# Attention: P times V one unit behind the transposes of P and next to them, two filled stretches per step in place of five single blocks

## The chip, the cores and the metric

The kernel runs on one core of a Trainium2 chip. The metric is the device time of one execution in microseconds (us); lower is better. The profile is one execution taken by the hardware profiler.

## What is computed

One layer of a streaming encoder on a sequence of 1024 rows of width 1024. Half of the mixer is a gated short convolution, the other half is attention of 8 heads of 64 in chunks of 64 rows: a chunk sees itself and the 8 chunks to its left, with a learned relative bias. Then follow an output projection and a SwiGLU FFN, with RMS norms around both.

```
h = rms_norm(x, g_pre_mix)
hc, bg, cg, q, k, v = split(h @ w_in, 6)
y_conv = bg * causal_conv3(cg * hc)
scores = (q * HEAD_DIM ** -0.5) @ k.T + bias        # band of 9 chunks of 64
o = softmax(scores) @ v
y = concat(group_rms_norm(y_conv), group_rms_norm(o)) @ w_out
x = x + rms_norm(y)
x = x + rms_norm(ffn(rms_norm(x)))
```

## The kernel before

The program is written engine by engine: the order of the instructions on each engine is that of the code, and semaphores order the engines against each other. Large products are made in three passes (a high and a low part of each operand).

The attention goes over four pairs of heads (`t` from 0 to 3), and each pair over nine steps (`s` from 0 to 8). A unit `u` is one head of the pair on 128 rows, so a pair has 16 units; their scores have 1, 2, 3, 4 and then always 5 blocks of 128 keys. For a unit TensorE makes the scores S (`scores`, L641; both units of a step together), VectorE adds the bias and finds the maximum (`add_bias`), ScalarE takes the exponential (`exp`), TensorE turns P block by block (`transpose_p`, L649, called T below), ScalarE copies up to 512 columns of the turned P from PSUM to SBUF and VectorE the 128 behind them (`read_pT`), TensorE multiplies with V (`times_v`, L655, called V below; the trace has two matmuls for each of its instructions), and VectorE copies the result out (`read_o`), which ScalarE then squares (`square_o`).

T writes columns 0 to 640 of the PSUM pair `PP[2]`, V writes columns 768 to 832 of the same pair. There is one such pair for this work, and the turned P has two buffers in SBUF (`pT[u % 2]`).

Between these, TensorE works on the projection of the next pair of heads, in pieces of 6 matmuls 128x512 (`piece` and `project`, L626, called a piece below). The table `FILLS` says how many pieces stand at each place of a step. A full step of the first three pairs has five pieces at five places: S, piece, T of `u`, piece, V of `u`, piece, T of `u+1`, piece, V of `u+1`, piece. The last pair has no next pair to prepare; it has three pieces in a step (behind the first T, behind the first V and behind the second T) and from step 6 on two (behind each T).

The projections also feed the convolution of the pair. Its statistics (`conv_stats`, 16 matmuls with two columns, L738) and its turned gains (`conv_norms`, L744) are written to `PP[2]` as well, between T and V in steps 5, 7 and 8. VectorE further does the taps of the convolution (`tap`), the low parts of the weights (`low_in`, L1379) and reads half projections (`read_half`). After step 8 the next pair begins, and after the last pair the output projection (`down`, L798).

Of the kernel before, what the change touches and what calls it, by code (L numbers as in the profile page):

```python
# [48 lines left out]
def trunk_layer(nc, x, w_in, w_conv, rel_bias, g_conv_out, g_attn_out, w_out, g_pre_mix, g_post_mix,  # L49
# [55 lines left out]
    with ctx:  # L105
# [3 lines left out]
        def sem(name):  # L109
            return ctx.enter_context(nc.semaphore(name))  # L110
# [201 lines left out]
        x2_rs = sem("x2_rs")  # L312
        pool_seq = sem("pool_seq")
        conv_norm = sem("conv_norm")
        oT_psum = sem("oT_psum")
        oT_read = sem("oT_read")
        e_copied = sem("e_copied")
# [58 lines left out]
        def chunk(t, f):  # L376
# [231 lines left out]
        def _(pe):  # L608
# [65 lines left out]
            def step(t, s):  # L674
                fills = FILLS[t == LAST]
                todo = iter(range(sum(map(sum, fills[:s])), sum(map(sum, fills[:s + 1]))))

                def fill(place):
                    for _ in range(fills[s][place]):
                        piece(t, next(todo))  # L680

                if s == 0:
                    pe.wait_ge(qk_ready, t * 2 + 2)
                if s < NT:

# [5 lines left out]
                fill(0)  # L691
                if s == 0:

                    if t > 0:
# [11 lines left out]
                    return  # L706
                for h in range(2):
# [11 lines left out]
                    if t < LAST and (s, h) == STATS_AT:  # L719
                        pe.wait_ge(conv_sq, t + 1)  # L720
                        conv_stats(PP[2])
                    if t < LAST and (s, h) in NORMS_AT:
                        pe.wait_ge(conv_rs, t + 1)
                        conv_norms(PP[2], 4 * NORMS_AT.index((s, h)), 4)
                    times_v(u)
                    fill(2 + 2 * h)

            def transpose_o(t, pair):

# [224 lines left out]
        def _(act):  # L954
# [104 lines left out]
            def step(t, s):  # L1059
                u = 2 * (s - 1)  # L1060
                more = t < LAST
                if s == 0:
# [5 lines left out]
                    if more:  # L1068
                        read_half(t, 0, 0)
                    return  # L1070
                if s < NT:
                    exp(t, 2 * s)
                read_pT(t, u)
                if s < NT:
                    exp(t, 2 * s + 1)

                if more and s == 1:
                    read_half(t, 0, 1)
                if more and s == 6:
                    read_half(t, 3, 1)  # L1080
                if more and s == 7:
                    spread_conv(t)
                if s == (3 if more else 3):
                    high_in(t, 3 if more else 2)
                if more and s == 5:
                    high_in(t, 4)
                if more and s == 8:
# [5 lines left out]
                square_o(t, u)  # L1093

                if not more and s == 1:
                    read_half(t, 0, 0)
                if more and s == 5:
                    read_half(t, 3, 0)
                if more and s == 8:
                    high_in(t, 6)  # L1100
                if not more and s == 8:
                    split_out_a(0)
                read_pT(t, u + 1)

                if not more and s == 2:
                    read_half(t, 0, 1)
                if more and s == 6:
                    high_in(t, 5)
                if more and s == 8:
                    high_k(t)  # L1110
                square_o(t, u + 1)
# [5 lines left out]
                if more and s == 6:  # L1117
                    read_half(t, 4, 0)
                if more and s == 7:
                    read_half(t, 4, 1)  # L1120
                if more and s == 8:
                    read_half(t, 5, 0)
                    read_half(t, 5, 1)
# [239 lines left out]
        def _(dve):  # L1363
# [82 lines left out]
            def read_o(t, u, at):  # L1446

                dve.wait_ge(o_psum, unit(t, u) + 1)
                if t < LAST and at == STATS_AT:
                    ts(var[:, :], PP[2][:, 0:16], 1.0 / HD, EPS, ALU.mult, ALU.add).then_inc(conv_var, 1)  # L1450
                if t < LAST and at in NORMS_AT:
                    half = 512 * NORMS_AT.index(at)
                    chain(stt(row(t, 512, half), PP[2][:, 0:512], cur[:, 3:4], row(CV, 512, half), ALU.mult, ALU.mult))
                nc.vector.tensor_copy(o_raw[:, u // 2, (u % 2) * HD:(u % 2 + 1) * HD],  # L1454
                                      PP[2][:, OUT_AT:OUT_AT + HD]).then_inc(unit_free, 1)

            def tap(n):
                if n == 0:
# [35 lines left out]
            def step(t, s):  # L1494
# [4 lines left out]
                if s == 0:  # L1499
# [6 lines left out]
                        o_finish(t, PP[2])  # L1506
                    chain(nc.vector.tensor_copy(cur[:, :], params[:, t, :]))
                    return
                if s < NT:
                    add_bias(t, 2 * s + 1)  # L1510
                if u >= 8:
                    read_pT(t, u)

                if more and s == 2:
                    read_half(t, 1, 0)
                if more and s == 3:
                    tap(0)
                    low_in(t, 3)
                if more and s == 5:
                    low_in(t, 4)  # L1520
                if more and s == 8:
                    low_q(t)
                if not more and s == 3:
                    low_in(t, 2)
# [6 lines left out]
                read_o(t, u, (s, 0))  # L1531

                if more and s == 3:
                    tap(1)
                if not more and s == 5:
                    read_half(t, 1, 1)
                if not more and s == 6:
                    tap(2)
                if more and s == 8:
                    low_in(t, 6)  # L1540
                if not more and s == 8:
                    split_out_a(0)
                if u + 1 >= 8:
                    read_pT(t, u + 1)
# [7 lines left out]
                if more and s == 8:  # L1552
                    low_k(t)
                if not more and s == 6:
                    low(OUT0 + 1, out_slot(0), 0)
                read_o(t, u + 1, (s, 1))

                if more and s == 1:
                    low_in(t, 2)
                if more and s == 2:  # L1560
# [4 lines left out]
                    read_half(t, 1, 0)  # L1565
                if not more and s == 5:
                    tap(0)
                if s == 8:

                    chain(stt(o_eps[:, :], lsum[:, :], EPS, lsum[:, :], ALU.mult, ALU.mult))  # L1570
# [81 lines left out]
                dve.wait_ge(t_lo, 2 * m + 2)  # L1652

            def conv_last_stats(_):
                dve.wait_ge(conv_stat, 1)
                ts(var[:, :], PP[3][:, 0:16], 1.0 / HD, EPS, ALU.mult, ALU.add).then_inc(conv_var, 1)

            def conv_last(_):
                dve.wait_ge(conv_norm, 1)
# [196 lines left out]
```

## Time and profile before

| | us |
|---|---|
| median of 3 runs (1225.88 to 1227.97) | 1226.23 |
| the profiled execution | 1226.69 |
| its span, first to last instruction | 1224.9 |
| TensorE busy | 1184.9 (97%) |
| VectorE busy | 630.6 (51%) |
| ScalarE busy | 452.8 (37%) |

Times within the trace are in us from the start of the span. A row of the timeline is a run of like instructions of one engine: its start, its length up to the modelled end of the last one, the operation, and in square brackets the idle time before it with what ended it. Matmuls overlap, so what a run takes from the next one is the distance between the starts of two rows, not its length.

### The profile page before, as it was taken

What the parts mean: (1) busy time and instruction counts of PE and PEld (TensorE: products, weight loads), DVE (VectorE), ACT (ScalarE), POOL (GpSimd) and SP (SyncE); (2) the same over time, 40 slices, a digit from 0 to 9 for tenths busy, and PEclk for the clock granted to TensorE, in tenths of its full rate; (3) what the DMA queues carried; (4) which work ended last, traced back from release to release, by engine and by line L of the source; (5) the groups of instructions that cost most, each with busy time, mean ns of one, the idle gap of its engine ahead of it and who ended that gap; (6) DMA issues with size and microseconds to landing.
All of it is one profiled execution on the core that took longest, in us unless ns stands there. A gap on an engine that the chain in (4) does not pass through costs nothing.

```text
span 1224.9 us, 16087 instructions
## 1 busy us (share of the span) xinstructions
PE 1184.9 (97%) x5832; PEld 979.4 (80%) x5832; DVE 630.6 (51%) x1142; ACT 452.8 (37%) x843; POOL 92.4 (8%) x116
## 2 busy tenths in 40 slices
PE   6999999999999999989999999999999999999997
PEld 5878877887886787868888888888888888888885
DVE  6334334344333545795666666666666533338336
ACT  5334433433444435663323222233223322344322
POOL 4000000000000012131000000000000020001000
PEclk8999999999999999999999999999999999999999
DMA  8211011111011042442232231222211293244421
GB/s 267 78 35 35 18 35 35 35 36 35 18 36 35 18 153 106 161 166 86 73 100 85 69 103 61 93 86 68 86 51 51 96 384 103 86 171 160 166 86 69
DMA packets 91873, 111.34 MB, mean 91 GB/s; under 512 B 3488, under 2 KB 73128, under 8 KB 91824
## 3 DMA queue, kind: packets, MB, share of 16 engines
q1 hardware_dynamic: 83488, 80.23, 20.3%
q0 software_dynamic: 7184, 26.26, 5.7%
q10 hardware_dynamic: 1152, 4.19, 0.9%
q8 instruction: 31, 0.51, 0.2%
q14 instruction: 18, 0.15, 0.0%
HBM read 93.87 MB, written 16.80 MB: 90 GB/s over the span
## 4 chain that ended last, share of the span: by engine, by line
PE 89%; DVE 5%; ACT 3%; issue 2%; POOL 1%; DMA 0%; SPq 0%; ACTq 0%; DVEq 0%; POOLq 0%
PE psum L892 31%; PE psum L798 24%; PE psum L626 23%; PE psum L655 4%; PE psum L649 2%; PE psum L641 2%; DVE ws L1379 2%; PE psum L617 1%; ACT misc L975 1%; PE psum L738 1%; ACT ws L962 1%; DVE hT L1392 1%; DMA arena<-in_g_pre_mix 0%; ACT arena L1015 0%; POOL x2rs L505 0%
## 5 line engine op out<-in xcount | busy, mean ns | idle before, releaser
L626 PE MATMUL psum<-hT,ws 128*128 128x512 f32 (+1 forms) x1368 | 349.5, 400 | 1.5 <-DVE arena L1634 1.1
L626 PEld LDWEIGHTS psum<-hT,ws 128*128 128x128 f32 x1368 | 243.8, 190 | 50.3 <-issue 3.9
L798 PE MATMUL psum<-ws,hT 128*128 128x512 f32 x1056 | 239.8, 389 | 0.4 <-DVE hT L1773 0.4
L798 PEld LDWEIGHTS psum<-ws,hT 128*128 128x128 f32 x1056 | 198.2, 188 | 41.9 <-DVE ws L1379 0.8
L892 PE MATMUL psum<-arena_r,ws 128*128 128x512 f32 x960 | 224.1, 389 | 0.0
L892 PEld LDWEIGHTS psum<-arena_r,ws 128*128 128x128 f32 x960 | 180.2, 188 | 37.4
L1379 DVE TENSOR_TENSOR ws<-raw,ws 128x1024 fp32r<-128x1024 f32 x90 | 110.0, 1223 | 161.4 <-ACT ws L1302 125.8
L892 PE MATMUL psum<-hT,ws 128*128 128x512 f32 x720 | 169.8, 389 | 0.0
L892 PEld LDWEIGHTS psum<-hT,ws 128*128 128x128 f32 x720 | 135.2, 188 | 28.0
L1726 DVE TENSOR_TENSOR misc<-misc,psum 128x512 f32<-128x512 f32 x100 | 68.7, 687 | 105.5 <-PE psum L892 105.4
L1302 ACT ACTIVATE ws<-raw 128x1024 fp32r<-128x1024 f32 x44 | 46.7, 1061 | 150.2 <-PE psum L798 135.1
L798 PE MATMUL psum<-ws 128*128 128x512 f32 x384 | 90.9, 395 | 1.1 <-DVE ws L1607 0.8
L798 PEld LDWEIGHTS psum<-ws 128*128 128x128 f32 x384 | 71.9, 190 | 16.4 <-DVE ws L1379 1.2
L1249 ACT ACTIVATE ws<-o_raw 128x512 fp32r<-128x512 f32 x40 | 25.3, 633 | 137.6 <-DVE o_raw L1704 109.5
L655 PEld LDWEIGHTS psum<-arena,misc 128*128 128x128 f32 x480 | 62.0, 191 | 12.6 <-ACT misc L1021 5.8
L655 PE MATMUL psum<-arena,misc 128*128 128x64 f32 x480 | 61.6, 270 | 4.7 <-ACT misc L1021 2.7
L1249 ACT ACTIVATE ws<-raw 128x512 fp32r<-128x512 f32 x80 | 49.8, 623 | 39.6 <-PE psum L892 39.6
L1721 DVE TENSOR_TENSOR ws<-raw,ws 128x512 fp32r<-128x512 f32 x80 | 55.2, 691 | 5.9
L1454 DVE COPY o_raw<-psum 128x64 f32<-128x64 f32 x64 | 14.3, 223 | 83.1 <-PE psum L655 82.9
L1028 ACT ACTIVATE sq_junk<-o_raw 128x64 f32<-128x64 f32 x64 | 16.4, 257 | 95.8 <-DVE o_raw L1454 95.6
L1021 ACT ACTIVATE misc<-psum 128x512 f32<-128x512 f32 (+3 forms) x64 | 32.9, 514 | 32.3 <-PE psum L649 30.5
L1015 ACT ACTIVATE arena<-arena,nmax 128x640 f32<-128x640 f32 (+2 forms) x32 | 23.0, 719 | 39.6 <-DVE nmax L1440 39.6
(155 smaller groups left out, 1021.5 us busy)
## 6 DMA issues: line engine op xcount, KB each, us to landing
raw<-in_w_ffn_in SPq DMA_DIRECT2D x44, 512.0 KB, 3.8
raw<-in_w_ffn_out SPq DMA_DIRECT2D x44, 512.0 KB, 3.3
raw<-in_w_in SPq DMA_DIRECT2D x24, 512.0 KB, 3.7
raw<-in_w_out SPq DMA_DIRECT2D x18, 512.0 KB, 3.3
arena<-in_x SPq DMA_DIRECT2D x16, 512.0 KB, 8.2
act_scratch<-arena POOLq DMA_DIRECT2D x16, 512.0 KB, 2.9
arena<-act_scratch POOLq DMA_DIRECT2D x16, 512.0 KB, 6.7
x_scratch<-arena ACTq DMA_DIRECT2D x8, 512.0 KB, 2.7
```

Source lines behind the costliest of these rows:

```text
L626: last = mm(PP[pair][:, at:end], w[wp], hT[:, hp, k, at:end], start=(k == 0 and (wp, hp) == (0, 0)), stop=(k == KT - 1 and wp == 1))
L641: last = mm(PP[h][:, at:end], q_parts[qp][heads, s * P:(s + 1) * P], k_parts[kp][heads, first * P + at - start:first * P + end - start], s ...
L649: last = tr(PP[2][:, j * P:(j + 1) * P], s_sb[u % 4][:, j * P:(j + 1) * P], ident[:, :])
L655: last = mm(PP[2][:, OUT_AT:OUT_AT + HD], pT[u % 2][:, j * P:(j + 1) * P], row(V, HD, (first + j) * P + h * HD), start=(j == 0), stop=(j = ...
L798: last = mm(pair[:, half * 512:(half + 1) * 512], ap[:, tile * P:(tile + 1) * P], ws[:, slot, wp, half * 512:(half + 1) * 512], start=(fir ...
L892: last = mm(blocks(bank), w[:, k * P:(k + 1) * P], b_operand(i, part, k), start=fresh_bank and k == 0 and w is hi and part == 0, stop=k == ...
L1021: go(pT[u % 2][:, 0:min(n, 512)], PP[2][:, 0:min(n, 512)], ACT.Copy).then_inc(pT_act, 1)
L1249: go(w_op(i)[0], w_raw[i], ACT.Copy).then_inc(w_hi, 1)
L1302: go(ws[:, ffn_slot(c), 0, :], raw[:, c % 2, :], ACT.Copy).then_inc(w_hi, 1)
L1379: tt(ws[:, slot, 1, :], raw[:, raw_slot, :], ws[:, slot, 0, :].bitcast(F32), ALU.subtract).then_inc(w_split, 1)
L1721: tt(lo, w_raw[i], hi.bitcast(F32), ALU.subtract).then_inc(w_split, 1)
L1726: tt(out, a, bank, ALU.add).then_inc(made, 1)
```

## The change

On TensorE, T of a unit is now followed at once by V of the unit before it, and the pieces stand in two stretches behind these: two and three pieces in a full step, one and two (later one and one) in the last pair. V of the last unit of a pair stands alone in step 8, ahead of the last pieces. The waits move with this: T of `u` now waits until the copies of the unit before it are made and the result two units back has been read. The statistics and gains of the convolution stand between two pieces, with semaphores of their own, and VectorE reads them in steps of its own. On ScalarE and VectorE the copies of the turned P stand ahead of the second exponential and the second bias, `read_o` and `square_o` follow one unit later, and the other tasks of a step are dealt out anew. The wait for the last `read_o` moves from ahead of the output projection to its third tile.

```diff
-        FILLS = {False: [(1, 2, 3)] + [(1, 1, 1, 1, 1)] * 7 + [(0, 1, 1, 1, 4)],
-                 True: [(1, 1, 1)] + [(0, 1, 1, 1, 0)] * 5 + [(0, 1, 0, 1, 0)] * 3}
-        STATS_AT, NORMS_AT = (5, 0), ((7, 1), (8, 0))
+        FILLS = {False: [(1, 2, 3)] + [(2, 3)] * 7 + [(2, 1, 4)],
+                 True: [(1, 1, 1)] + [(1, 2)] * 5 + [(1, 1)] * 2 + [(1, 0, 1)]}
+        CONV_AT = {(5, 0): "stats", (7, 1): 0, (8, 0): 1}
...
                 for h in range(2):
-                    u = 2 * (s - 1) + h
-                    if u == 0 and t > 0:
+                    pe.wait_ge(exp_done, unit(t, u + h) + 1)
+                    if u + h > 0:
+                        copied(t, u + h - 1)
+                        pe.wait_ge(unit_free, unit(t, u + h))
+                        conv_read(t, s, h)
+                    elif t > 0:
                         pe.wait_ge(oT_read, t)
-                    if u > 0:
-                        pe.wait_ge(unit_free, unit(t, u) + 1)
-                    pe.wait_ge(exp_done, unit(t, u) + 1)
-                    transpose_p(u)
-                    fill(1 + 2 * h)
-                    pe.wait_ge(pT_act, unit(t, u) + 1)
-                    if u >= 8:
-                        pe.wait_ge(pT_dve, t * 8 + u - 7)
...
-                    times_v(u)
-                    fill(2 + 2 * h)
+                    transpose_p(u + h)
+                    if u + h > 0:
+                        times_v(u + h - 1)
+                    conv = CONV_AT.get((s, h)) if t < LAST else None
+                    if conv is None:
+                        fill(h)
+                        continue
+                    piece(t, next(todo))
+                    copied(t, u + h)
+                    if conv == "stats":
                         pe.wait_ge(conv_sq, t + 1)
-                        conv_stats(PP[2])
+                        conv_stats(PP[2]).then_inc(conv_stat, 1)
+                    else:
                         pe.wait_ge(conv_rs, t + 1)
+                        conv_norms(PP[2], 4 * conv, 4).then_inc(conv_norm, 1)
+                    for _ in range(fills[s][h] - 1):
+                        piece(t, next(todo))
+                if s == NT:
+                    copied(t, u + 1)
+                    pe.wait_ge(unit_free, unit(t, u + 1) + 1)
+                    times_v(u + 1)
+                    fill(2)
+
+            def copied(t, u):
+
+                pe.wait_ge(pT_act, unit(t, u) + 1)
+                if u >= 8:
+                    pe.wait_ge(pT_dve, t * 8 + u - 7)
...
-            pe.wait_ge(unit_free, PAIRS * UNITS + 1)
...
+                    if p == 0 and n == 2:
+                        pe.wait_ge(unit_free, PAIRS * UNITS + 1)
```

On TensorE, a full step of the first three pairs in the order before (the rows are step 6 of the first pair; L641 is S, L649 T, L655 V and L626 the pieces):

```order
L641 MATMUL psum<-ws 128x384 x6
L641 MATMUL psum<-ws 128x256 x6
L626 MATMUL psum<-hT,ws 128x512 x6
L649 MATMUL psum<-ident,arena 128x128 x5
L626 MATMUL psum<-hT,ws 128x512 x6
L655 MATMUL psum<-arena,misc 128x64 x5
L626 MATMUL psum<-hT,ws 128x512 x6
L649 MATMUL psum<-ident,arena 128x128 x5
L626 MATMUL psum<-hT,ws 128x512 x6
L655 MATMUL psum<-arena,misc 128x64 x5
L626 MATMUL psum<-hT,ws 128x512 x6
```

And the same step now (the lines are L642, L650, L656 and L627 there):

```order
L642 MATMUL psum<-ws 128x384 x6
L642 MATMUL psum<-ws 128x256 x6
L650 MATMUL psum<-ident,arena 128x128 x5
L656 MATMUL psum<-arena,misc 128x64 x5
L627 MATMUL psum<-hT,ws 128x512 x12
L650 MATMUL psum<-ident,arena 128x128 x5
L656 MATMUL psum<-arena,misc 128x64 x5
L627 MATMUL psum<-hT,ws 128x512 x18
```

The same instructions stand in five runs of pieces before and in two now, and each V is that of the unit before.

On VectorE, step 6 of the last pair before (L1434 to L1440 are `add_bias`, L1444 `read_pT`, L1454 `read_o`, L1461 `tap`, L1379 the low part of a weight):

```order
L1434 MEMSET gate 128x1
L1436 ISA misc,omax<-psum,arena 128x640
L1436 ISA omax 128x1
L1440 TENSOR_SCALAR nmax<-omax 128x1
L1444 COPY misc<-psum 128x128
L1461 SCALAR_TENSOR_TENSOR arena<-arena,cur 128x1024
L1454 COPY o_raw<-psum 128x64
L1461 SCALAR_TENSOR_TENSOR arena<-arena,cur 128x1024
L1444 COPY misc<-psum 128x128
L1379 TENSOR_TENSOR ws<-raw,ws 128x1024
L1454 COPY o_raw<-psum 128x64
```

And now (L1460 to L1466, L1470, L1475, L1493 and L1405 are the same operations):

```order
L1475 COPY o_raw<-psum 128x64
L1470 COPY misc<-psum 128x128
L1460 MEMSET gate 128x1
L1462 ISA misc,omax<-psum,arena 128x640
L1462 ISA omax 128x1
L1466 TENSOR_SCALAR nmax<-omax 128x1
L1493 SCALAR_TENSOR_TENSOR arena<-arena,cur 128x1024
L1475 COPY o_raw<-psum 128x64
L1470 COPY misc<-psum 128x128
L1493 SCALAR_TENSOR_TENSOR arena<-arena,cur 128x1024
L1405 TENSOR_TENSOR ws<-raw,ws 128x1024
```

Each `read_o` and `read_pT` now stand together, ahead of the second bias and of the taps; the first bias of the step (not shown) is ahead of both lists.

## Rows read from the trace of the kernel before

**Rows 1.** Windows, four pairs: length; PE, PEld, DVE, ACT, POOL busy; clock; DMA.

```profile
core 0 of [0], span 1224.9 us
72.12:163.75 91.63, 90.79 (x523) 74.88 (x523) 34.19 (x100) 36.02 (x91) 5.84 (x2) 0.98 0.10 29
175.12:266.77 91.65, 90.79 (x523) 74.76 (x523) 34.12 (x100) 36.00 (x91) 5.80 (x2) 0.98 0.10 29
278.12:368.18 90.06, 89.22 (x523) 73.57 (x522) 34.12 (x100) 36.01 (x91) 5.80 (x2) 1.00 0.10 30
376.81:441.35 64.54, 58.96 (x374) 48.23 (x373) 27.27 (x94) 28.00 (x81) 0.00 (x0) 1.00 0.07 25
```

**Rows 2.** Timeline of TensorE, second pair, step 6: start, length, line.

```profile
228.97 1.15 PE L641 MATMUL psum<-ws 64*128 64x384 f32 x12
230.05 1.65 PE L626 MATMUL psum<-hT,ws 128*128 128x512 f32 x6
231.54 0.71 PE L649 MATMUL psum<-ident,arena 128*128 128x128 f32 x5
232.00 1.63 PE L626 MATMUL psum<-hT,ws 128*128 128x512 f32 x6
233.47 1.22 PE L655 MATMUL psum<-arena,misc 128*128 128x64 f32 x10
234.50 1.63 PE L626 MATMUL psum<-hT,ws 128*128 128x512 f32 x6
...
238.93 1.64 PE L626 MATMUL psum<-hT,ws 128*128 128x512 f32 x6
240.50 1.17 PE L641 MATMUL psum<-ws 64*128 64x384 f32 x12
```

**Rows 3.** Timeline of TensorE, second pair, step 8.

```profile
254.37 0.60 PE L744 MATMUL psum<-ident,arena 128*128 128x128 f32 x4
254.81 1.23 PE L655 MATMUL psum<-arena,misc 128*128 128x64 f32 x10
...
257.77 1.63 PE L626 MATMUL psum<-hT,ws 128*128 128x512 f32 x6
260.02 1.30 PE L655 MATMUL psum<-arena,misc 128*128 128x64 f32 x10 [0.62 <-DVE misc L1444]
261.13 5.71 PE L626 MATMUL psum<-hT,ws 128*128 128x512 f32 x24
```

**Rows 4.** Timeline of TensorE, second pair, step 3.

```profile
197.39 1.63 PE L626 MATMUL psum<-hT,ws 128*128 128x512 f32 x6
199.27 0.55 PE L649 MATMUL psum<-ident,misc 128*128 128x128 f32 x3 [0.24 <-DVE o_raw L1454]
```

**Rows 5.** Timeline of TensorE, second pair, step 5.

```profile
218.56 1.84 PE L738 MATMUL psum<-group,arena 128*128 128x2 f32 x16
...
221.43 2.91 PE L626 MATMUL psum<-hT,ws 128*128 128x512 f32 x6
224.13 1.01 PE L649 MATMUL psum<-ident,misc 128*128 128x128 f32 x5
```

**Rows 6.** Timeline of all engines, last pair, step 6.

```profile
417.40 0.76 PE L649 MATMUL psum<-ident,arena 128*128 128x128 f32 x5
...
417.92 1.63 PE L626 MATMUL psum<-hT,ws 128*128 128x512 f32 x6
...
420.20 1.30 PE L655 MATMUL psum<-arena,misc 128*128 128x64 f32 x10 [0.65 <-ACT misc L1021]
...
421.61 0.22 DVE L1454 COPY o_raw<-psum 128x64 f32<-128x64 f32 x1 [0.36 <-PE psum L655]
...
421.89 0.77 PE L649 MATMUL psum<-ident,arena 128*128 128x128 f32 x5 [0.39 <-DVE o_raw L1454]
```

**Rows 7.** Groups by line and form, all four pairs: busy us, mean ns of one.

```profile
L1436 DVE CUSTOM_DVE_ANT_0 misc<-psum,arena 128x640 f32<-128x640 f32 x16 | 13.2, 824 | 6.9 <-issue 6.9
...
L1444 DVE COPY misc<-psum 128x128 f32<-128x128 f32 x32 | 9.2, 287 | 24.3 <-PE psum L649 24.3
```

More of the change, by code:

```diff
@@ L314, in trunk_layer @@
         conv_norm = sem("conv_norm")
+        conv_mixed = sem("conv_mixed")
         oT_psum = sem("oT_psum")
@@ L690, in step @@
                     scores(t, s)
-                fill(0)
                 if s == 0:
+                    fill(0)
                     if t > 0:
@@ L706, in step @@
                     return
+                u = 2 * (s - 1)
                 for h in range(2):
[L708 to L716 removed]
@@ L728, in transpose_o, with conv_read @@
+            def copied(t, u):
+                pe.wait_ge(pT_act, unit(t, u) + 1)
+                if u >= 8:
+                    pe.wait_ge(pT_dve, t * 8 + u - 7)
+            def conv_read(t, s, h):
+                if t == LAST:
+                    return
+                if (s, h) == (5, 1):
+                    pe.wait_ge(conv_var, t + 1)
+                if (s, h) in ((8, 0), (8, 1)):
+                    pe.wait_ge(conv_mixed, 2 * t + 1 + h)
             def transpose_o(t, pair):
@@ L1070, in step @@
                     return
+                read_pT(t, u)
                 if s < NT:
                     exp(t, 2 * s)
[L1073 to L1080, printed above, removed]
                 if more and s == 7:
                     spread_conv(t)
-                if s == (3 if more else 3):
+                if s == 3:
                     high_in(t, 3 if more else 2)
@@ L1086, in step @@
                     high_in(t, 4)
+                if more and s == 7:
+                    read_half(t, 4, 0)
                 if more and s == 8:
@@ L1092, in step @@
                     split_out_w(1)
-                square_o(t, u)
+                if u > 0:
+                    square_o(t, u - 1)
+                read_pT(t, u + 1)
+                if s < NT:
+                    exp(t, 2 * s + 1)
+                if more and s == 1:
+                    read_half(t, 0, 1)
                 if not more and s == 1:
                     read_half(t, 0, 0)
+                if not more and s == 2:
+                    read_half(t, 0, 1)
                 if more and s == 5:
                     read_half(t, 3, 0)
+                if more and s == 6:
+                    read_half(t, 3, 1)
+                    high_in(t, 5)
                 if more and s == 8:
                     high_in(t, 6)
[L1101 to L1109, printed above, removed]
                     high_k(t)
-                square_o(t, u + 1)
+                square_o(t, u)
                 if more and s == 1:
@@ L1116, in step @@
                     square_conv(t)
-                if more and s == 6:
-                    read_half(t, 4, 0)
                 if more and s == 7:
                     read_half(t, 4, 1)
+                if not more and s == 8:
+                    split_out_a(0)
+                if s == NT:
+                    square_o(t, u + 1)
                 if more and s == 8:
@@ L1444, in read_pT, with read_o, conv_stats_read, conv_mix @@
                 nc.vector.tensor_copy(pT[u % 2][:, 512:BAND], PP[2][:, 512:BAND]).then_inc(pT_dve, 1)
-            def read_o(t, u, at):
+            def read_o(t, u):
                 dve.wait_ge(o_psum, unit(t, u) + 1)
[L1449 to L1453, printed above, removed]
                 nc.vector.tensor_copy(o_raw[:, u // 2, (u % 2) * HD:(u % 2 + 1) * HD],
                                       PP[2][:, OUT_AT:OUT_AT + HD]).then_inc(unit_free, 1)
+            def conv_stats_read(t):
+                dve.wait_ge(conv_stat, t + 1)
+                ts(var[:, :], PP[2][:, 0:16], 1.0 / HD, EPS, ALU.mult, ALU.add).then_inc(conv_var, 1)
+            def conv_mix(t, part):
+                half = 512 * part
+                dve.wait_ge(conv_norm, 2 * t + part + 1)
+                stt(row(t, 512, half), PP[2][:, 0:512], cur[:, 3:4], row(CV, 512, half), ALU.mult, ALU.mult
+                    ).then_inc(conv_mixed, 1)
             def tap(n):
@@ L1508, in step @@
                     return
+                if u > 0:
+                    read_o(t, u - 1)
+                if u >= 8:
+                    read_pT(t, u)
                 if s < NT:
                     add_bias(t, 2 * s + 1)
[L1511 to L1515, printed above, removed]
                 if more and s == 3:
@@ L1519, in step @@
                 if more and s == 5:
+                    conv_stats_read(t)
                     low_in(t, 4)
                 if more and s == 8:
+                    conv_mix(t, 1)
                     low_q(t)
@@ L1530, in step @@
                     low(OUT0 + 2, out_slot(1), 1)
-                read_o(t, u, (s, 0))
+                read_o(t, u)
+                if u + 1 >= 8:
+                    read_pT(t, u + 1)
+                if more and s == 2:
+                    read_half(t, 1, 0)
                 if more and s == 3:
@@ L1538, in step @@
                     tap(2)
+                    low(OUT0 + 1, out_slot(0), 0)
+                if more and s == 7:
+                    conv_mix(t, 0)
                 if more and s == 8:
                     low_in(t, 6)
[L1541 to L1544, printed above, removed]
+                    low_k(t)
                 if more and s == 3:
@@ L1551, in step @@
                     low_in(t, 5)
[L1552 to L1556, printed above, removed]
                 if more and s == 1:
@@ L1567, in step @@
                     tap(0)
+                if not more and s == 8:
+                    split_out_a(0)
+                if s == 8:
+                    read_o(t, u + 1)
                 if s == 8:
@@ L1654, in conv_last_stats @@
             def conv_last_stats(_):
-                dve.wait_ge(conv_stat, 1)
+                dve.wait_ge(conv_stat, PAIRS)
                 ts(var[:, :], PP[3][:, 0:16], 1.0 / HD, EPS, ALU.mult, ALU.add).then_inc(conv_var, 1)
             def conv_last(_):
-                dve.wait_ge(conv_norm, 1)
+                dve.wait_ge(conv_norm, 2 * LAST + 1)
                 stt(row(PAIRS - 1), PP[3], cur[:, 3:4], row(CV), ALU.mult, ALU.mult).then_inc(mix_done, 1)
```

3 lines of the change are left out of this document (removed).

## The prediction

> **What bounds the kernel now.** I read the windows of the four pairs first. TensorE is busy for 90.79 of 91.63 us in the first pair, 90.79 of 91.65 in the second, 89.22 of 90.06 in the third, but 58.96 of 64.54 in the last; VectorE and ScalarE are busy for 34 to 36 us of the first three and 27 to 28 of the last [rows 1]. So TensorE sets the time all through the attention, and the two things to look for are what its own instructions lose at their borders and where it waits. What happens behind the attention is moved as a whole: the change leaves its instructions alone, and the first of them waits for TensorE.
>
> The timeline of a full step shows what a border costs, read as distances between starts. Five T take 0.46, five blocks of V 1.03, a piece between them 1.47, S 1.08, and a piece ahead of S 1.57; the whole step is 240.50 - 228.97 = 11.53 [rows 2]. Four pieces in one run are 5.71 long, a single one 1.63, so each further piece in a run costs (5.71 - 1.63) / 3 = 1.36, and a single one 0.11 more than that [rows 3]. But T gets that back: four transposes directly ahead of V take 254.81 - 254.37 = 0.44, 0.11 each [rows 3], which would make 0.55 for five, against the 0.46 ahead of a piece [rows 2]. Small and large matmuls hide each other's start, so five single blocks lose almost nothing to two stretches. Fewer borders alone are not where a large gain can come from.
>
> The waits are. In step 3 a piece and the T behind it are 199.27 - 197.39 = 1.88 apart instead of 1.47, T being held by the copy of the result, which stands behind taps and weights on VectorE [rows 4]. In step 8 a piece and V are 260.02 - 257.77 = 2.25 apart, V held by VectorE's copy of the turned P [rows 3]. In the last pair, with fewer pieces, V waits after its T (420.20 - 417.92 = 2.28 for a piece of 1.47), and the T behind it waits for the copy of the result (421.89 - 420.20 = 1.69 for a V of 1.03) [rows 6].
>
> The third loss is the clock. The mean granted clock is 0.98 in the first and second pair and 1.00 in the others [rows 1]. In the second pair it falls to the lower level behind the statistics of the convolution and V, which together take 221.43 - 218.56 = 2.87 without a piece between them: the next piece takes 224.13 - 221.43 = 2.70 instead of 1.47 and its T 1.01 by its length instead of 0.71 [rows 2, 5]. With 1.23 and 0.30, and a little of V before, I take 1.6 for each such fall.
>
> **The change, part by part.** No instruction of TensorE is added or taken away, so the sum has only borders, waits and the clock.
>
> *Borders.* The new full step is S 1.08, T, V 1.03, two pieces 1.47 + 1.36 = 2.83, T 0.55, V 1.03 and three pieces ahead of S 1.57 + 2 x 1.36 = 4.29. T directly behind S takes 417.92 - 417.40 = 0.52 ahead of a piece [rows 6], 0.06 more than behind a piece, so I take 0.55 + 0.06 = 0.61 ahead of V. The sum is 11.42 against 11.53. With 0.1 for each of the steps 1 to 7 of three pairs, that is 21 x 0.1 = **2.1 us**. It is nothing if pieces in a short run keep part of what a single one costs.
>
> *Step 3.* T now needs the result two units back instead of that of the unit just before it, and VectorE reads each result and copies each turned P ahead of the taps. The 0.4 per pair goes: 3 x 0.41 = **1.3**, rounded up for the refill. What is late next is `read_half` and the third tap at the end of VectorE's step; they have three pieces (4.3 us) of cover.
>
> *Step 8.* V held by VectorE's copy loses 2.25 - 1.47 = 0.78, and V itself 1.11 instead of 1.03 (261.13 - 260.02) [rows 2, 3]. In the new order the copy stands ahead of the weights and of the low part of K, and one piece and a V lie between T and what needs it. **2.5** for three pairs. The copy of the very last result is now behind those weights, by about 1 us (a weight's low part); it leads to the norm of the pair's output, which is needed after five more pieces and the transposes of V.
>
> *The clock.* The statistics now have a piece on either side, so V no longer follows them. I take both falls as gone: 2 x 1.6 = **3.2**. If only the place of the fall moves, nothing.
>
> *The last pair.* What it would take without waiting I get from the third pair, which did not lose clock: 90.06, less the 21 pieces that the last pair lacks (21 x 1.36 = 28.6), less the statistics (2.87 less V's 1.03 to 1.17, about 1.7) and the two gains (2 x 0.44 [rows 3]), less the waits of steps 3 and 8 (1.25), leaves 57.6. So 64.54 - 57.6 = 6.9 us are waits. To hold them away, a single piece has to cover the copies. From the start of T: T 0.6, then V 1.03, then the piece 1.47, so the next T is due at 3.1. It needs VectorE to read V's result and to copy the last 128 columns of the turned P. From the start of V to a T released by that read 1.69 pass now [rows 6]; with the copy, 0.29 [rows 7], and one more hand-over of some 0.05, everything is there at 0.6 + 1.69 + 0.34 = 2.6. The bias ahead of it on VectorE (0.82 for its long part [rows 7]) starts with the end of S and lies beside T and V. So **0.5 us are to spare**, and I expect no wait in steps 1 to 7. In step 8 no piece stands between the last T and the last V: V of the unit before starts, the read and the copy take 1.69 + 0.34 = 2.03, V itself only 1.03, so 1.0 is lost. With 7 x 0.1 at the borders the pair gains 6.9 + 0.7 - 1.0 = **6.6**.
>
> The sum is 2.1 + 1.3 + 2.5 + 3.2 + 6.6 = 15.7. The profiled execution took 1226.69, 1.8 more than its span of 1224.9 [rows 1], and I leave what lies around the span as it is; so the sum gives **1211.0**. The median of the runs shown is 0.5 below the profiled one, well inside the range.
>
> *A rule that speaks against it.* The last pair already runs V, S and T one behind the other without a piece, and waits besides, and its granted clock is 1.00, the 2.4 GHz level [rows 1, 6]. The Trainium skill, page "TensorE: Matmul & The Clock Gate", part on the transpose in TensorE's transpose mode, says that a transpose does not count as busy in the way other matmuls do and that the full clock does not engage for it. By that rule the new stretch of S, T and V, 2.7 us in every full step, would invite a fall each time, and the time would be the 1235 of the third rival below; by the row it is 1211.
>
> **The rivals.**
>
> *The falls stay.* Both falls happen anyway, at the same place or another. For it: they came behind the statistics in only two of three pairs with the same order, so their place is partly chance. Against it: the 2.87 without a piece shrink to 1.7. 1211.0 + 3.2 = **1214.2**.
>
> *The waits move.* The 0.5 to spare in the last pair is used up by something that stands ahead of the two copies on VectorE or ScalarE (a late exponential, a weight), and one stretch per step waits as it does now. For it: the tasks are dealt out anew and VectorE's step 6 there holds two taps and a weight. Against it: each of these stands behind the copies. Seven steps at 2.28 - 1.47 = 0.81 are 5.7: **1216.7**.
>
> *The clock falls in every full step.* In steps 4 to 8 of the first three pairs S, T and V (1.08 + 0.61 + 1.03 = 2.7) now stand without a piece, as long as the statistics and V did, and the clock falls behind them as it did there. 15 falls at 1.6 are 24: **1235**, slower than before. It decides from ten falls on (10 x 1.6 = 16). The last pair speaks against it.
>
> *Nothing comes of it.* What TensorE gains is waited for again behind the attention, because loads of the output projection set its start: **1226**. The first output tiles follow the last V of before with no gap but the wait for its result, so I give this little.
>
> **How the numbers follow.** Chances: the forecast 0.68, the falls stay 0.12, the waits move 0.12, the clock falls everywhere 0.04, nothing 0.04. The forecast's own range is 1208 (borders at their best, the 1.0 in step 8 hidden) to 1213 (borders worth nothing). The range has to take in the two next rivals: 1207.5 to 1217. A change of 0.2% (2.5 us) is about what a measurement of this kernel can tell from none; beyond it on the faster side lie the forecast and the first two rivals, 0.92; same 0.04; slower 0.04.
>
> **What would show it.** In the profile after: a full step of the first three pairs of 11.4 from S to S; a granted clock of 1.00 in all four windows; the stretch of the last pair from its first S to the output projection of 58 instead of 64.54; no wait of T or V in the list of waits but one of about 1 us for the last V (the wait for the scaled output at the start of a pair stays). A clock under 0.97 in the windows, or waits of T on ScalarE's or VectorE's copies in most steps of the last pair, would make it wrong.

## The result, and the profile after

| | before | after |
|---|---|---|
| median, us | 1226.06 (1224.19 to 1227.97, 4 runs) | 1209.96 (1208.69 to 1211.3, 4 runs) |
| profiled execution, us | 1226.69 | 1210.19 |
| its span, us | 1224.9 | 1208.4 |

The ratio is 0.9869, with a 95% interval of 0.985 to 0.9887: faster by 1.3%, 16.1 us. The forecast was 1211.0.

The windows of the four pairs answer to [rows 1] (length, then busy us of PE, PEld, DVE, ACT and POOL, granted clock, DMA; PE is TensorE, PEld its weight loads, DVE VectorE, ACT ScalarE and POOL GpSimd). They run from S of step 1 to the first S of the next pair, in the last pair to the output projection; step 0 of each pair lies between them:

```profile
73.18:161.26 88.08, 88.08 (x523) 73.72 (x522) 33.19 (x100) 34.41 (x91) 6.75 (x2) 1.00 0.11 31
172.61:260.64 88.03, 88.03 (x523) 73.74 (x522) 33.12 (x100) 34.39 (x91) 6.64 (x2) 1.00 0.11 31
271.98:360.02 88.04, 88.04 (x525) 73.75 (x524) 33.12 (x100) 34.40 (x91) 6.64 (x2) 1.00 0.11 31
368.65:425.87 57.22, 56.66 (x373) 47.77 (x373) 26.87 (x96) 27.86 (x83) 0.21 (x1) 1.00 0.09 28
```

The pairs gain 3.55, 3.62, 2.02 and 7.32, together 16.5. TensorE is busy through the whole of the first three, the clock is 1.00 in all four, and the three are alike to 0.05 us. Outside the windows the two executions differ by little that cancels: S of step 1 of the first pair starts 1.06 later (73.18 against 72.12), and what follows the attention takes 1208.4 - 425.87 = 782.5 instead of 783.6. The first is not the change's doing: ahead of that S all kernels below have the same instructions, and it stands between 71.39 and 74.56 in their profiles. The second goes with the granted clock between 510 and 560, which was 0.97 before and is 1.00 after. Where two kernels are a few us apart, the windows therefore tell more than the medians.

The timeline of TensorE for step 6 of the first pair answers to [rows 2]:

```profile
123.39 1.16 PE L642 MATMUL psum<-ws 64*128 64x384 f32 x12
124.48 0.77 PE L650 MATMUL psum<-ident,arena 128*128 128x128 f32 x5
125.08 1.23 PE L656 MATMUL psum<-arena,misc 128*128 128x64 f32 x10
126.12 3.00 PE L627 MATMUL psum<-hT,ws 128*128 128x512 f32 x12
128.96 0.71 PE L650 MATMUL psum<-ident,arena 128*128 128x128 f32 x5
129.51 1.23 PE L656 MATMUL psum<-arena,misc 128*128 128x64 f32 x10
130.54 4.37 PE L627 MATMUL psum<-hT,ws 128*128 128x512 f32 x18
134.84 0.44 PE L642 MATMUL psum<-ws 64*128 64x384 f32 x2
```

From S to S it takes 11.45, against 11.53 before. T ahead of V takes 0.60 behind S and 0.55 behind a piece, V 1.04, two pieces 2.84 and three 4.30: the parts of the forecast to within 0.02.

The timeline of all engines for step 6 of the last pair answers to [rows 6]:

```profile
404.42 0.77 PE L650 MATMUL psum<-ident,arena 128*128 128x128 f32 x5
...
405.02 1.23 PE L656 MATMUL psum<-arena,misc 128*128 128x64 f32 x10
...
406.05 1.64 PE L627 MATMUL psum<-hT,ws 128*128 128x512 f32 x6
...
406.28 0.23 DVE L1475 COPY o_raw<-psum 128x64 f32<-128x64 f32 x1 [0.60 <-PE psum L656]
...
406.42 0.28 DVE L1470 COPY misc<-psum 128x128 f32<-128x128 f32 x1
...
407.53 0.71 PE L650 MATMUL psum<-ident,arena 128*128 128x128 f32 x5
```

The next T starts 3.11 after the first, as worked out. VectorE has read V's result and copied the turned P by 406.70, 2.28 after it. With about 0.1 from the end of a copy to what it releases (seen at the last V below), 0.7 us are to spare where the forecast had 0.5. In step 8 no piece covers this, and the last V waits:

```profile
421.50 1.23 PE L656 MATMUL psum<-arena,misc 128*128 128x64 f32 x10
...
422.77 0.22 DVE L1475 COPY o_raw<-psum 128x64 f32<-128x64 f32 x1 [1.32 <-PE psum L656]
...
422.91 0.28 DVE L1470 COPY misc<-psum 128x128 f32<-128x128 f32 x1
...
423.29 1.30 PE L656 MATMUL psum<-arena,misc 128*128 128x64 f32 x10 [0.56 <-DVE misc L1470]
```

From V to V 1.79 instead of 1.03, 0.76 lost. The list of TensorE's waits in the attention has this one and the old one for the scaled output at a pair's start, and nothing else (us in total, times, longest):

```profile
PE psum L759 <- DVE arena L1616: 2.5, 3, 1.8
PE psum L656 <- DVE misc L1470: 0.6, 1, 0.6
```

### The profile page after: what moved, and what is told of

Read it like the earlier page. It is cut to its first block, busy times and chain, and to the rows that moved or that the text cites. A ratio compares the mean times of both kernels' runs of the same rounds, so it can differ in the third digit from the quotient of the medians.

```text
span 1208.4 us, 16092 instructions
## 1 busy us (share of the span) xinstructions
PE 1174.4 (97%) x5832; PEld 975.5 (81%) x5832; DVE 626.7 (52%) x1142; ACT 447.1 (37%) x843; POOL 94.6 (8%) x116
## 4 chain that ended last, share of the span: by engine, by line
PE 92%; DVE 3%; ACT 1%; POOL 1%; issue 1%; DMA 1%; SPq 0%; ACTq 0%; DVEq 0%; POOLq 0%
PE psum L920 32%; PE psum L627 25%; PE psum L825 24%; PE psum L656 4%; PE psum L650 3%; PE psum L642 2%; PE psum L618 1%; DVE ws L1405 1%; ACT misc L1003 1%; DMA arena<-in_g_pre_mix 1%; PE psum L765 1%; DVE hT L1418 1%; POOL x2rs L506 0%; DVE arena L1659 0%; PE psum L785 0%
## 5 line engine op out<-in xcount | busy, mean ns | idle before, releaser
L627 PE MATMUL psum<-hT,ws 128*128 128x512 f32 (+1 forms) x1368 | 331.4, 393 | 2.1 <-DVE arena L1668 1.1
L627 PEld LDWEIGHTS psum<-hT,ws 128*128 128x128 f32 x1368 | 247.1, 189 | 50.2 <-issue 2.7
L1405 DVE TENSOR_TENSOR ws<-raw,ws 128x1024 fp32r<-128x1024 f32 x90 | 109.9, 1222 | 147.7 <-ACT ws L1328 125.9
L825 PE MATMUL psum<-ws 128*128 128x512 f32 x384 | 90.1, 392 | 0.8 <-DVE ws L1641 0.8
L656 PE MATMUL psum<-arena,misc 128*128 128x64 f32 x480 | 60.7, 268 | 0.6 <-DVE misc L1470 0.6
L656 PEld LDWEIGHTS psum<-arena,misc 128*128 128x128 f32 x480 | 58.9, 192 | 1.3 <-issue 0.7
L1475 DVE COPY o_raw<-psum 128x64 f32<-128x64 f32 x64 | 14.3, 223 | 77.3 <-PE psum L656 77.1
L1462 DVE CUSTOM_DVE_ANT_0 misc<-psum,arena 128x640 f32<-128x640 f32 (+2 forms) x32 | 19.9, 622 | 36.8 <-issue 36.8
L1295 ACT ACTIVATE misc<-misc 128x512 f32<-128x512 f32 x20 | 12.7, 633 | 55.7 <-DVE misc L1760 55.7
```

The lines of the kernel that those rows point to most:

```text
L627: last = mm(PP[pair][:, at:end], w[wp], hT[:, hp, k, at:end], start=(k == 0 and (wp, hp) == (0, 0)), stop=(k == KT - 1 and wp == 1))
L656: last = mm(PP[2][:, OUT_AT:OUT_AT + HD], pT[u % 2][:, j * P:(j + 1) * P], row(V, HD, (first + j) * P + h * HD), start=(j == 0), stop=(j = ...
L825: last = mm(pair[:, half * 512:(half + 1) * 512], ap[:, tile * P:(tile + 1) * P], ws[:, slot, wp, half * 512:(half + 1) * 512], start=(fir ...
L1405: tt(ws[:, slot, 1, :], raw[:, raw_slot, :], ws[:, slot, 0, :].bitcast(F32), ALU.subtract).then_inc(w_split, 1)
```

## The experiments

The theory to test: the gain comes from waits and from the clock, and grouping the pieces is worth little by itself. The rivals: two stretches in place of five blocks do it (fewer borders); the new deal of tasks on ScalarE and VectorE does it; the falls of the clock come and go by chance of place.

**The new order in the last pair alone, and in the first three alone.** Both orders stand in one kernel, and each pair takes one (`NEW = (LAST,)`, then `range(LAST)`).

```diff
-                    step(t, s)
+                    (step if t in NEW else old_step)(t, s)
```

> The new order in the last pair alone, the first three pairs in the old one. Waits and clock (the forecast's theory): the last pair takes 57 to 58 us instead of 64.5 and the first three 90 to 92 as before, so about 7 us less than before, 1219. Fewer borders (the rival: the gain comes from two stretches in place of five): the last pair has only 16 stretches instead of 21, so it gains 2 us at most, 1224.

> The new order in the first three pairs alone. Waits and clock: 88 us for each of them instead of 90 to 92, of which about 1.6 in a pair with a fall of the clock; the last pair 64 as before; about 9 us less than before, 1217, and with the run of the last pair alone the two gains add up to the whole. Fewer borders: nearly the whole gain of 16 is here, 1211.

The last pair alone gives 1218.75 against 1227.01 beside it, ratio 0.9936 (0.9922 to 0.995); the first three alone 1217.75, ratio 0.9926 (0.9912 to 0.994). The two savings, 8.3 and 9.3, make 17.5, which agrees with the whole of 16.1 within the intervals. Windows of the second and the last pair, first of the kernel with the last pair alone:

```profile
174.66:264.72 90.06, 89.20 (x524) 73.56 (x523) 34.12 (x100) 36.02 (x91) 5.81 (x2) 1.00 0.10 30
...
376.34:433.56 57.22, 56.66 (x373) 47.76 (x373) 26.83 (x96) 27.88 (x83) 0.21 (x1) 1.00 0.09 28
```

and of the kernel with the first three:

```profile
172.57:260.63 88.06, 88.06 (x525) 73.73 (x524) 33.13 (x100) 34.40 (x91) 6.64 (x2) 1.00 0.11 31
...
368.64:432.64 64.00, 58.73 (x373) 48.18 (x373) 26.97 (x92) 27.97 (x80) 0.00 (x0) 1.00 0.08 25
```

Each pair has the length of its own order, to 0.6 us. The pair with the fewest stretches to lose gains most, which speaks against fewer borders.

**Grouping without the lag.** The kernel before, with its table of pieces alone changed: V of the same unit behind three or two pieces, and T directly behind V.

```diff
-  FILLS = {False: [(1, 2, 3)] + [(1, 1, 1, 1, 1)] * 7 + [(0, 1, 1, 1, 4)],
-           True: [(1, 1, 1)] + [(0, 1, 1, 1, 0)] * 5 + [(0, 1, 0, 1, 0)] * 3}
+  FILLS = {False: [(1, 2, 3)] + [(0, 3, 0, 2, 0)] * 7 + [(0, 2, 0, 1, 4)],
+           True: [(1, 1, 1)] + [(0, 2, 0, 1, 0)] * 5 + [(0, 1, 0, 1, 0)] * 3}
```

> The kernel before with its pieces in two stretches (three behind the first T, two behind the second) but V of the same unit behind them, and T of the next unit directly behind V. Waits and clock: T now waits for the copy of the result in every step (1.7 us from V to T instead of 1.03), a full step takes about 12.0 instead of 11.5, and the time is 5 to 10 us above before, 1231 to 1236. Fewer borders: 10 us or more below before, 1216 or less.

1238.72, ratio 1.0095 (1.0081 to 1.0109): slower. The timeline of TensorE in steps 7 and 8 of the third pair shows the price:

```profile
357.29 1.22 PE L655 MATMUL psum<-arena,misc 128*128 128x64 f32 x10
358.83 0.76 PE L649 MATMUL psum<-ident,misc 128*128 128x128 f32 x5 [0.32 <-DVE o_raw L1454]
...
362.61 1.23 PE L655 MATMUL psum<-arena,misc 128*128 128x64 f32 x10
364.95 0.77 PE L649 MATMUL psum<-ident,arena 128*128 128x128 f32 x5 [1.10 <-DVE o_raw L1454]
```

From V to T 1.54, and 2.34 where VectorE also reads the gains of the convolution from the same place; this second wait I had not counted, and the kernel lies above my 1236. Two stretches without the lag lose.

**The lag without grouping.** V one unit behind, but single blocks between S, T and V (only the convolution's blocks keep a piece on either side).

```diff
-  FILLS = {False: [(1, 2, 3)] + [(2, 3)] * 7 + [(2, 1, 4)],
-           True: [(1, 1, 1)] + [(1, 2)] * 5 + [(1, 1)] * 2 + [(1, 0, 1)]}
+  FULL = (1, 1, 1, 1, 1)
+  FILLS = {False: [(1, 2, 3)] + [FULL] * 4 + [(0, 1, 2, 1, 1), FULL, (1, 1, 1, 0, 2), (0, 0, 2, 0, 1, 4)],
+           True: [(1, 1, 1)] + [(0, 1, 0, 1, 1)] * 5 + [(0, 1, 0, 1, 0)] * 2 + [(0, 1, 0, 0, 0, 1)]}
...
                     transpose_p(u + h)
+                    fill(1 + 2 * h)
                     if u + h > 0:
                         times_v(u + h - 1)
```

> The changed kernel, V still one unit behind, but not next to T: the pieces stand again as single blocks between S, T and V, except that the statistics and gains of the convolution keep a piece on either side. Waits and clock: no wait comes back and the clock stays, a full step takes 11.5 instead of 11.45; 0 to 3 us above the changed kernel, 1210 to 1213. Fewer borders: near the kernel before, 1222 or more.

1217.66, ratio 0.9924 (0.991 to 0.9938): a miss. The first three pairs were as expected, 88.7 each. The last took 63.1: there I had left no piece between V and the T behind it, and T waited, as these rows of its step 6 show:

```profile
410.44 1.22 PE L657 MATMUL psum<-arena,misc 128*128 128x64 f32 x10
...
411.85 0.28 DVE L1472 COPY misc<-psum 128x128 f32<-128x128 f32 x1
...
412.38 0.74 PE L651 MATMUL psum<-ident,arena 128*128 128x128 f32 x5 [0.72 <-DVE misc L1472]
```

From V to T 1.94 instead of 1.03. So where the piece stands matters: V may follow T at once, but T directly behind V waits for the copy of V's result. With a piece there:

```diff
-           True: [(1, 1, 1)] + [(0, 1, 0, 1, 1)] * 5 + [(0, 1, 0, 1, 0)] * 2 + [(0, 1, 0, 0, 0, 1)]}
+           True: [(1, 1, 1)] + [(0, 1, 1, 1, 0)] * 5 + [(0, 0, 1, 1, 0)] * 2 + [(0, 0, 1, 0, 0, 1)]}
```

> As the earlier run with V one unit behind and single blocks, but in the last pair a piece now stands between V and the T behind it, where the earlier run had none and T waited 0.66 to 0.99 us for the copy of V's result in each step. Lag with no border gain: 88.7 us for each of the first three pairs as in the earlier run, no wait of T in the last pair, which takes 57.5 to 58.5 us: 1212 to 1213.5, so that grouping itself is worth 2 to 3 us. V next to T needed: the last pair stays at 61 us or more, 1216 or above.

1214.63, ratio 0.9898 (0.9881 to 0.9915), with windows of the second and last pair of

```profile
174.03:262.70 88.67, 88.67 (x525) 73.73 (x524) 32.87 (x100) 34.95 (x91) 6.65 (x2) 1.00 0.10 30
...
371.36:429.83 58.47, 56.75 (x373) 48.66 (x373) 26.60 (x96) 28.65 (x83) 0.21 (x1) 1.00 0.09 28
```

The windows are about as expected, the time is 1 us above. One V still stands directly ahead of T, at the border of steps 7 and 8 of the last pair, and T waits there:

```profile
419.67 1.22 PE L657 MATMUL psum<-arena,misc 128*128 128x64 f32 x10
421.83 0.74 PE L651 MATMUL psum<-ident,arena 128*128 128x128 f32 x5 [0.94 <-DVE misc L1472]
```

From V to T 2.16, where V takes about 1.03: some 1.1 of the 58.47 is this wait. The four windows together are 3.1 above those of the changed kernel (0.6 in each of the first three, 1.25 in the last), 1.1 of it the wait, so grouping on top of the lag is worth some 2 us of the 16, nearly all in the first three pairs. The medians, from different rounds of measurement, are 4.7 apart. The other 1.6 lie outside the attention: in the two profiles S of step 1 of the first pair stands 0.84 later (74.02), and what follows the attention takes 0.74 longer, with a granted clock of 0.97 against 1.00 between 510 and 560.

**Only the copies ahead, and the copies back.** First the kernel before with the copies of the turned P ahead of the exponential and of the second bias; then the changed kernel with these (and `read_o`) behind them. The edit on ScalarE of the first; the second is its reverse:

```diff
-                if s < NT:
-                    exp(t, 2 * s)
                 read_pT(t, u)
                 if s < NT:
+                    exp(t, 2 * s)
                     exp(t, 2 * s + 1)
```

> The kernel before, with the copies of the turned P ahead of the exponential on ScalarE and ahead of the second bias on VectorE, as the change has them; TensorE's order untouched. Lag (the forecast's theory: the last pair gains because V and the next T come later): only the waits of V behind the first T go, those of T behind the copy of the result stay; the last pair 59.5 to 61 us, 4 to 5 us below before in all, 1221 to 1222. New deal of tasks (the rival: the order on ScalarE and VectorE does it): the last pair 57 to 58 us, 1219 or less.

> The changed kernel with the copies of the turned P (and VectorE's read of the result) put back behind the exponential on ScalarE and behind the second bias on VectorE. Lag: the copies are made about 3.0 us after T began and are needed at 3.1, so the last pair loses 0 to 1.5 us and the first three nothing: 1210 to 1211.5. New deal of tasks: the last pair goes back by 4 us or more, 1214 or above.

The first gives 1223.15, ratio 0.9973 (0.9961 to 0.9984), the second 1211.26, ratio 0.9879 (0.9863 to 0.9895). The windows of the last pair, 60.83 and 58.34:

```profile
376.45:437.28 60.83, 57.16 (x373) 48.77 (x372) 27.06 (x94) 28.68 (x81) 0.00 (x0) 1.00 0.08 27
```

```profile
369.31:427.65 58.34, 57.64 (x373) 47.26 (x373) 26.96 (x96) 27.49 (x83) 0.21 (x1) 1.00 0.09 28
```

The order of the tasks alone brings 3.7 of the last pair's 7.3, because V's waits behind ScalarE go; T's behind the copy of the result stay, 3.4 us in the list of waits (2.4 before):

```profile
PE psum L649 <- DVE o_raw L1453: 3.4, 5, 1.3
```

It also costs: the first three pairs take 90.8 each, 0.7 more than the third before, since T of step 3 now waits 1.0 for the copy of the result. So this run lies above the 1221 to 1222 expected, though its last pair is in the range. With the lag, the same order matters by 1.1 only. So the lag carries the gain, and the deal of tasks gives it its slack.

**The statistics of the convolution, next to V or between pieces.** First the kernel before with the piece behind V moved between the statistics and V; then the changed kernel with the statistics behind both pieces.

```diff
                     if t < LAST and (s, h) == STATS_AT:
                         pe.wait_ge(conv_sq, t + 1)
                         conv_stats(PP[2])
+                        fill(2 + 2 * h)
...
                     times_v(u)
-                    fill(2 + 2 * h)
+                    if t == LAST or (s, h) != STATS_AT:
+                        fill(2 + 2 * h)
```

```diff
                     if conv == "stats":
+                        piece(t, next(todo))
                         pe.wait_ge(conv_sq, t + 1)
                         conv_stats(PP[2]).then_inc(conv_stat, 1)
```

> The kernel before with the statistics of the convolution between two pieces, in the first three pairs; for that the piece behind V of that unit goes ahead of V, so that the next T stands directly behind V and waits for the copy of the result (0.7 to 0.9 us a pair). Clock by the statistics next to V: no fall in the four windows (1.00), 3.2 less for the falls and 2 to 3 more for the waits, 1225 to 1226. Falls by chance of place: still two falls somewhere in the attention, 1228 to 1229.

> The changed kernel with the statistics behind both pieces instead of between them, so that T and V follow at once. Clock by the statistics next to T and V: the clock falls behind them in two or three of the three pairs, 3 to 5 us, and T waits for VectorE's read of the statistics, 0.4 to 0.6 a pair: 1214 to 1216. Falls by chance of place: only the wait, 1211 to 1212, clock 1.00 in the windows.

The first gives 1224.94, ratio 0.9989 (0.9979 to 0.9998), all four windows at 1.00, the second of them:

```profile
173.78:264.38 90.60, 89.35 (x524) 73.63 (x523) 34.11 (x100) 35.98 (x91) 5.80 (x2) 1.00 0.10 30
```

The second kernel gives 1212.92, ratio 0.9894 (0.9877 to 0.9912), with falls in the first and third pair. That is less than the 1214 to 1216 expected, although its windows are 4.5 above those of the changed kernel: in its profile S of step 1 of the first pair stands at 71.39, 1.8 earlier. Its first three windows, and TensorE behind the statistics of the first pair:

```profile
71.39:161.53 90.14, 89.78 (x525) 75.05 (x524) 33.18 (x100) 34.42 (x91) 6.75 (x2) 0.98 0.10 30
172.87:261.32 88.45, 88.09 (x523) 73.78 (x522) 33.12 (x100) 34.41 (x91) 6.65 (x2) 1.00 0.10 31
272.67:362.74 90.07, 89.71 (x524) 74.99 (x524) 33.11 (x100) 34.41 (x91) 6.65 (x2) 0.98 0.10 30
```

```profile
113.94 1.84 PE L766 MATMUL psum<-group,arena 128*128 128x2 f32 x16
116.13 0.74 PE L650 MATMUL psum<-ident,misc 128*128 128x128 f32 x5 [0.36 <-DVE var L1481]
...
117.95 5.78 PE L627 MATMUL psum<-hT,ws 128*128 128x512 f32 x18
```

The wait of T is 0.4 a pair (88.45 against 88.03), and each fall costs 1.65 (90.1 against 88.45): the three pieces are 5.78 long instead of 4.37. In this kernel, where nothing but the place of the statistics differs from the changed one, the falls came back with small work at once behind them, though not in each pair.

**Two more edits.** In step 8 of the last pair the last piece goes between the last T and the last V, and VectorE scales the output of a pair ahead of the next low part.

```diff
-                 True: [(1, 1, 1)] + [(1, 2)] * 5 + [(1, 1)] * 2 + [(1, 0, 1)]}
+                 True: [(1, 1, 1)] + [(1, 2)] * 5 + [(1, 1)] * 2 + [(1, 1, 0)]}
...
-                    low_in(t, 1)
                     if t > 0:
                         o_scale(t)
+                    low_in(t, 1)
+                    if t > 0:
                         o_finish(t, PP[2])
```

> The changed kernel with two edits: in step 8 of the last pair the last piece goes between the last T and the last V, and at the start of a pair VectorE scales the output of the pair before ahead of the low part of the next weight. Forecast by the waits of the profile after: the 0.75 us wait of the last V goes, and the waits of the transposes of the output shrink by up to 1.15 each (0.55, 0.55 and 1.15): 3.0 us below the changed kernel, 1207. Rival: the scale is not what is late there, or the weight is late for its piece instead: 0 to 1 us below, 1209 to 1210.

1209.15, ratio 0.9853 (0.9837 to 0.987). From TensorE's list of waits between 74 and 460, and the window of the last pair:

```profile
PE psum L759 <- DVE arena L1617: 0.6, 1, 0.6
```

```profile
367.70:424.08 56.38, 56.38 (x373) 47.58 (x373) 26.15 (x91) 27.11 (x80) 0.00 (x0) 1.00 0.11 37
```

The wait of the last V is gone, and those of the scaled output are 0.6 instead of 2.5. From S of step 1 of the first pair to the output projection it takes 424.08 - 74.56 = 349.5 against 425.87 - 73.18 = 352.7 of the changed kernel: 3.2 less, the forecast 3.0. Yet the median is 0.8 below the changed kernel and in the range of the rival; the two intervals against before overlap, so I do not call it faster. In this profile the gain is taken back outside the attention: its first S of step 1 stands 1.4 later (74.56), and what follows the attention takes 1.5 longer, with a lower granted clock between 510 and 560 (first this run, then the changed kernel):

```profile
510.00:560.00 50.00, 47.00 (x224) 39.13 (x223) 40.52 (x45) 27.27 (x38) 10.01 (x13) 0.93 0.39 127
```

```profile
510.00:560.00 50.00, 44.38 (x223) 36.67 (x224) 40.85 (x46) 27.84 (x39) 10.59 (x14) 1.00 0.41 132
```

Whether the two edits bring the lower clock there or met it by chance is not shown.

## Why the prediction was right

*TensorE sets the time, and borders are nearly neutral.* Right. The full step went from 11.53 to 11.45 (11.42 forecast). The third pair, which lost no clock in either profile, went from 90.06 to 88.04; the terms for it were 0.7 at borders, 0.43 in step 3 and 0.83 in step 8, together 2.0. Single steps 1 to 5, 7 and 8 cannot be compared as they stand, because the lag moves a part of V out of the early steps into step 8.

*The clock.* The two pairs that had a fall lost 1.57 and 1.59 more than the third before [rows 1] and lose nothing now; the term was 3.2. That it has to do with the small work next to the statistics is borne out by the runs: in profiles with the statistics next to V or T there were falls in 2 of 3 pairs (before), 1 (last pair alone), 0 (copies ahead), 0 (grouping without lag) and 2 (statistics next to T); with pieces on both sides in none of 21 pairs of seven profiles. But it does not bring a fall by itself, and what else decides is not shown. The run with the copies ahead leaves TensorE's order as it was, has no fall, and its 11 executions lie within 1.2 us, where the 21 of the kernel before in that round spread over 5.7. So the missing falls of the kernel before with its statistics between pieces prove little alone. 3.2 is what this one profile lost, and an execution can lose less or more; that the term came out so close is in part luck.

*The last pair.* Right in kind: the waits go. The size, 7.3 instead of 6.6, is near by terms that are off in opposite directions. The subtraction took 1.36 for each of the 21 pieces that the last pair lacks. That is the price of a further piece in a run; in the old order they stand alone. Step 6 of the last pair, put together without its waits from the distances of [rows 2] and [rows 6] (1.08 + 0.52 + 1.47 + 1.03 + 0.46 + 1.47, and 1.15 for V ahead of S, as below), takes 7.18, 4.35 less than the 11.53 of a full step, so each of its three missing pieces is worth 1.45. With this the pair without waits comes to about 55.8 by estimate, and the waits of the old order to 8.7 instead of 6.9. Against that, the 0.7 at borders is not there. Without any wait the new order takes 56.4 (the window of the run with two more edits), some 0.6 more than the old one would and not 0.7 less. The wait of the last V came out at 0.76 instead of 1.0: the read of the result begins 1.27 after V (422.77 - 421.50) and not 1.41 (421.61 - 420.20 [rows 6]), and the copy ends only 0.20 behind the end of the read, since the two overlap. No wait stands in steps 1 to 7.

The rows of the kernel before for V directly ahead of S, from step 6 to step 7 of the last pair (1.15):

```profile
423.89 1.22 PE L655 MATMUL psum<-arena,misc 128*128 128x64 f32 x10
425.04 1.16 PE L641 MATMUL psum<-ws 64*128 64x384 f32 x12
```

*The rule that spoke against it.* The granted clock stayed at 1.00, the 2.4 GHz level, with S, T and V one behind the other in every full step of the first three pairs. The Trainium skill, page "TensorE: Matmul & The Clock Gate", section "PE-mode transpose", says that a transpose does not count as busy in the way other matmuls do. The granted clock here neither shows nor refutes this, since S and V stand in the same stretch; the falls that the rule gave cause to expect did not come.

*What I had wrong beside it.* I took "next to T" as one thing. The runs part it: V behind T is free, T behind V costs 0.5 to 1.1 where the copy of the result is awaited (1.54 to 2.16 from V to T instead of 1.03). The gain hangs on the lag (T of a unit waits for the result of two units back, with pieces between) and not on the grouping, which adds some 2 us in the first three pairs and nothing to speak of in the last.

## What to carry to other kernels

When an engine is busy all through a stage, read the distances between starts before you group its work: here small and large matmuls hid each other's start, and five blocks cost 0.08 us more than two stretches in 11.5. Price a block by where it stands: alone or as a further one in a run. What a software pipeline buys is that the consumer of a slow hand-over (PSUM to SBUF and back to TensorE) comes a stage later, with work in between; count for each hand-over what stands between its producer and its consumer, in both directions, the return of the buffer too. Where less work is left to fill with, as in the last pair, that is where the lag pays most.

## What the runs showed of the hardware

A transpose ahead of another small matmul takes 0.11 us (four ahead of V 0.44 [rows 3]), and the last ahead of a large one 0.03 (five ahead of a piece 0.46 [rows 2]), with the large one's first taking that much longer. No border between them has a price of its own beyond about 0.1 at S (a piece ahead of S 1.57 instead of 1.47 [rows 2]). The clock fell behind 16 matmuls of two columns with small work at once behind them in 5 of 15 pairs, each time at the cost of about 1.6 us, and in none of 21 pairs when a piece of six 128x512 matmuls stood on either side. What decides between the 5 and the other 10 is open.
